# GATE1's product split around the scores, and PEER's query weight ahead of GATE2's in the queue

**Trace summary.** The page is one execution under the profiler, slowest core; times in us unless marked ns, Lnnn a source line. Parts: engine busy times, 40 slices in busy tenths (PEclk is TensorE's granted clock), DMA queues, the critical chain, the costliest instruction groups (busy, mean ns, idle before and its releaser), DMA issues.

```text
span 270.9 us, 2937 instructions; the slowest of 8 cores (260.0 to 270.9 us)
## 1 busy us (share of the span) xinstructions
PE 159.3 (59%) x1146; PEld 93.9 (35%) x1146; DVE 133.0 (49%) x302; ACT 43.7 (16%) x72; POOL 98.2 (36%) x111
## 2 busy tenths in 40 slices
PE   6295999498976948999768340000000557636851
PEld 3155976377665735464425110000000104201110
DVE  2247577885965473215202993099999710000004
ACT  1234153215050121610114002000000020000000
POOL 4188530705152000000000677447777645560000
PEclk9996559989977975599975975555555555985575
DMA  6999999999999999934999999999999999999700
GB/s 178 300 304 347 320 350 323 349 326 344 332 341 346 339 340 342 326 119 128 288 312 341 283 332 300 295 333 318 325 321 345 325 294 336 312 317 374 308 21 19
DMA packets 14272, 80.27 MB, mean 296 GB/s; under 512 B 1897, under 2 KB 2345, under 8 KB 11058
## 3 DMA queue, kind: packets, MB, share of 16 engines
q1 hardware_dynamic: 4608, 46.16, 51.5%
q0 software_dynamic: 9344, 33.62, 37.7%
q10 hardware_dynamic: 306, 0.30, 0.4%
HBM read 79.95 MB, written 0.13 MB: 296 GB/s over the span
## 4 chain that ended last, share of the span: by engine, by line
DVE 36%; PE 21%; DMA 20%; another core or an unknown queue 6%; issue 6%; POOL 6%; ACT 3%; SPq 1%; POOLq 0%; DVEq 0%; ACTq 0%
DVE experts L724 13%; DMA experts<-peer_v,ids 8%; PE PS L817 7%; DMA slot<-wmid 6%; DMA slot<-ada 6%; DVE acc L515 6%; POOL experts L351 6%; PE PS L889 4%; PE PS L803 3%; DVE win_lo L521 2%; PE PS L795 2%; DVE hT_lo L559 2%; PE PS L745 1%; PE PS L930 1%
## 5 line engine op out<-in xcount | busy, mean ns | idle before, releaser
L997 PE MATMUL PS<-experts,wsel 128*32 128x256 f32 x256 | 34.4, 571 | 71.8 <-issue 65.5
L351 POOL DMA_INDIRECT experts<-peer_u,ids x32 | 30.4, 951 | 82.9 <-DVE ids L677 67.8
L997 PEld LDWEIGHTS PS<-experts,wsel 128*32 128x32 f32 x256 | 9.4, 135 | 96.8 <-issue 78.1
L724 DVE CUSTOM_DVE_ANT_0 experts<-experts,PS 128x1024 f32<-128x1024 f32 x32 | 36.7, 1215 | 0.0
L351 POOL DMA_INDIRECT experts<-peer_v,ids x32 | 30.5, 953 | 16.5 <-issue 8.8
L338 POOL TENSOR_TENSOR win_lo<-slot,win_hi 128x1024 fp32r<-128x1024 f32 x8 | 20.1, 2508 | 34.1 <-ACT win_hi L388 34.0
L817 PE MATMUL PS<-win_hi,hT_hi 128*128 128x512 f32 x48 | 22.5, 470 | 6.7 <-DVE win_lo L521 6.0
L515 DVE SCALAR_TENSOR_TENSOR acc<-slot,csil,acc 128x512 f32<-128x512 f32 x28 | 21.1, 752 | 1.0
L732 DVE TENSOR_TENSOR hq<-PS,gate 128x256 f32<-128x256 f32 x1 | 0.4, 425 | 42.9 <-PE PS L997 42.9
L817 PE MATMUL PS<-win_hi,hT_lo 128*128 128x512 f32 x48 | 21.4, 446 | 0.0
L889 PE MATMUL PS<-slot,csilr 128*32 128x256 f32 x256 | 19.0, 454 | 4.1 <-DMA slot<-wmid 4.1
(11 more groups left out here) (183 smaller groups left out, 218.3 us busy)
## 6 DMA issues: line engine op xcount, KB each, us to landing
slot<-wmid SPq DMA_DIRECT2D x11, 2048.0 KB, 22.9
slot<-win SPq DMA_DIRECT2D x8, 1280.0 KB, 37.0
slot<-ada SPq DMA_DIRECT2D x4, 2048.0 KB, 32.6
slot<-wmid SPq DMA_DIRECT2D x2, 1024.0 KB, 15.0
hn<-x SPq DMA_DIRECT2D x2, 512.0 KB, 4.8
skT<-skt SPq DMA_DIRECT2D x1, 512.0 KB, 12.7
experts<-peer_u,ids POOLq DMA_INDIRECT x32
experts<-peer_v,ids POOLq DMA_INDIRECT x32
```

The source lines that it names most:

```text
L351: pool.indirect_dma_start(expert(n), None, peer_u if n < GATHERS else peer_v, bass.IndirectOffsetOnAxis(ap=ids[:, r:r + 1], axis=0))\
L724: dve.tensor_tensor_reduce(out=u, in0=u, in1=PS[:, 2048:3072], scale=1.0, scalar=0.0, op0=ALU.mult, op1=ALU.add, accum_out=dots[:, n:n + 1 ...
L997: last = mm(quad(2, 0, j), wsel3[:, n, :], expert(GATHERS + n)[:, QC * j:QC * j + QC], start=n == 0, stop=n == GATHERS - 1)
```

**Starting point.**

| | us |
|---|---|
| time, median of 3 runs (lowest, highest) | 271.69 (271.48, 272.22) |
| the profiled execution, first to last instruction on the slowest core | 270.9 |
| the same on the fastest core | 260.0 |
| PE busy | 159.3 |
| DVE busy | 133.0 |
| POOL busy | 98.2 |
| ACT busy | 43.7 |

**Task.**

```python
mod = silu(c) @ w_ada + b_ada
shift1, scale1, gate1, shift2, scale2, gate2 = split(mod, 6)
h = normalize(x) * (1 + scale1) + shift1
proj = h @ w_in + b_in                       # fourier 256 | q 768 | k 768 | v 768
mix = concat([fourier(proj), attention(q, k, v)]) @ w_out + b_out
x = layer_norm(ALPHA * x + (1 + gate1) * mix, ln1_gain, ln1_bias)
h = normalize(x) * (1 + scale2) + shift2
q = h @ w_peer_q                             # 8 heads x 2 halves x 64
sub = q . peer_subkeys                       # top 16 of 128 in each half, then top 16 of the 256 sums
ids, gates = top experts, softmax of their sums
act = gelu(peer_u[ids] . h)
y = sum(gates * act * peer_v[ids])
x = layer_norm(ALPHA * x + (1 + gate2) * y, ln2_gain, ln2_bias)
```

**Modification.** PEERQ's and GATE2's places in the numbering and in the packed weights are exchanged: GATE2 now belongs to slots 0 and 1, PEERQ to slots 2 and 3. SyncE still asks for PEERQ first, now after `pe_gate`; the sub-keys `skT` follow PEERQ instead of SHIFT2, and GATE2 is last, after `pe_z`. GATE1's product is made in two halves (chunks 0 to 3 after the first two turned key blocks, chunks 4 to 7 behind the scores) in bank 1 instead of bank 6. The matmul that opens OUT's sum with its bias row moves ahead of the value products, into bank 5. On ScalarE a load of the Exp table comes early, the exponentials stand ahead of the copy of the Fourier part, and the Sqrt table load moves behind the copies of the turned probabilities. VectorE takes up GATE2's factor behind the dots instead of ahead of them.

```diff
--- before.py
+++ after.py
@@ -198,7 +198,7 @@
         ADA, WIN = [0, 2, 4, 6], [1, 3, 5, 7]
-        OUT, GATE1, SCALE2, SHIFT2, PEERQ, GATE2 = 8, 10, 12, 14, 16, 18
+        OUT, GATE1, SCALE2, SHIFT2, GATE2, PEERQ = 8, 10, 12, 14, 16, 18
         ada3 = [piece[n][:, :].rearrange("p (k n) -> p k n", k=KD) for n in ADA]
@@ -254,7 +254,8 @@
             sp.dma_start(const[:, :], table).then_inc(in_table, 16)
-            for n in range(20):
+            for n in (*range(16), PEERQ, PEERQ + 1, GATE2, GATE2 + 1):
                 slot = piece[n % 8]
@@ -262,12 +263,12 @@
                     sp.wait_ge(pe_win, (n - 8) // 2 + 1)
-                if n in (16, 17):
+                if n == PEERQ:
+                    sp.wait_ge(pe_gate, 1)
+                if n == GATE2:
...
                     sp.wait_ge(pe_z, 1)
-                if n in (18, 19):
-                    sp.wait_ge(pe_gate, 1)
                 if n in ADA:
@@ -278,7 +279,7 @@
                     sp.dma_start(slot[:, 0:4096], wmid[n - 8]).then_inc(in_piece[n], 16)
-                if n == SHIFT2:
+                if n == PEERQ + 1:
@@ -416,6 +417,7 @@
             act.activation(qz3[64:128, 2, :], bank(7, 128, 256)[64:128, :], ACT.Copy).then_inc(qz_ok, 1)
+            act.activation(eps[:, 1:2], eps[:, 0:1], ACT.Exp)
             act.wait_ge(pe_v, 1)
@@ -425,23 +427,23 @@
             act.activation(keyT3[:, 2:4, :], bank(6).rearrange("p (n t) -> p n t", n=2), ACT.Copy).then_inc(kT_act, 1)
+            for i in range(NI):
+                act.wait_ge(smax_ok, i + 1)
+                act.activation(prob3[:, i, :], prob3[:, i, :], ACT.Exp, bias=smax[:, 3 + i:4 + i],
+                               accum_out=ssum[:, i:i + 1]).then_inc(exp_ok, 1)
             act.wait_ge(pe_mixa, 1)
...
             for i in range(NI):
-                act.wait_ge(smax_ok, i + 1)
-                act.activation(prob3[:, i, :], prob3[:, i, :], ACT.Exp, bias=smax[:, 3 + i:4 + i],
-                               accum_out=ssum[:, i:i + 1]).then_inc(exp_ok, 1)
-            act.activation(eps[:, 1:2], eps[:, 0:1], ACT.Sqrt)
-            for i in range(NI):
                 act.wait_ge(pe_pT, i + 1)
...
                     .then_inc(pT_ok, 1)
+            act.activation(eps[:, 1:2], eps[:, 0:1], ACT.Sqrt)
             root()
...
             act.wait_ge(pe_mod2, 1)
-            act.activation(mod2[:, :], bank(0), ACT.Copy).then_inc(mod2_ok, 1)
+            act.activation(mod2[:, :], bank(2), ACT.Copy).then_inc(mod2_ok, 1)
             act.wait_ge(h2T_ok, 1)
@@ -600,9 +602,9 @@
             dve.wait_ge(pe_gate, 1)
-            link(dve.tensor_scalar(gate1[:, :], bank(6, 0, QC), 1.0, None, ALU.add))
+            link(dve.tensor_scalar(gate1[:, :], bank(1, QC, 2 * QC), 1.0, None, ALU.add))
             dve.wait_ge(pe_z, 1)
-            link(dve.tensor_tensor(hq[:, :], bank(3, 0, QC), gate1[:, :], ALU.mult))
+            link(dve.tensor_tensor(hq[:, :], bank(5, QC, 2 * QC), gate1[:, :], ALU.mult))
             link(dve.scalar_tensor_tensor(x1[:, :], xqs[:, :], ALPHA, hq[:, :], ALU.mult, ALU.add))
@@ -698,9 +700,6 @@
-            dve.wait_ge(pe_gate, 2)
-            link(dve.tensor_scalar(gate2[:, :], bank(3, 0, QC), 1.0, None, ALU.add))
-            link(dve.tensor_scalar(x1[:, :], x1[:, :], ALPHA, None, ALU.mult))
             dve.wait_ge(gexp_ok, 2)
@@ -726,6 +725,9 @@
             weights(1)
+            dve.wait_ge(pe_gate, 2)
+            link(dve.tensor_scalar(gate2[:, :], bank(3, 0, QC), 1.0, None, ALU.add))
+            link(dve.tensor_scalar(x1[:, :], x1[:, :], ALPHA, None, ALU.mult))
@@ -861,23 +863,7 @@
-            def key_pairs(pairs, b, tiles):
-                for n in pairs:
-                    for t in tiles:
-                        last = flip(bank(b, (n % 2) * S + 128 * t, (n % 2) * S + 128 * t + 128),
-                                    keys3[:, t, 128 * n:128 * n + 128])
-                last.then_inc(pe_kT, 1)
-            pe.wait_ge(rope_k, 1)
-            key_pairs((0, 1), 0, (0,))
-            pe.wait_ge(rope_k, 2)
-            key_pairs((0, 1), 0, (1,))
-            pe.wait_ge(rope_q, 1)
-            pe.wait_ge(zt_ok, 1)
-            key_pairs((2, 3), 6, (0, 1))
-            key_pairs((4, 5), 3, (0, 1))
-            def quad_product(first, left, n, a, done=None, opening=None, chunks=range(KD)):
+            def quad_product(first, left, n, a, done=None, opening=None, chunks=range(KD), opened=False):
@@ -887,13 +873,33 @@
                         last = mm(quad(n, a, j), left(k), mid3(first + k // 4)[:, k % 4, QC * j:QC * j + QC],
-                                  start=k == 0 and opening is None, stop=k == KD - 1, skip_group_check=True)
+                                  start=k == 0 and opening is None and not opened, stop=k == KD - 1,
+                                  skip_group_check=True)
                 if done is not None:
...
+            def key_pairs(pairs, b, tiles):
+                for n in pairs:
+                    for t in tiles:
+                        last = flip(bank(b, (n % 2) * S + 128 * t, (n % 2) * S + 128 * t + 128),
+                                    keys3[:, t, 128 * n:128 * n + 128])
+                last.then_inc(pe_kT, 1)
+            pe.wait_ge(rope_k, 1)
+            key_pairs((0, 1), 0, (0,))
+            pe.wait_ge(csilr_ok, 1)
+            pe.wait_ge(v_ok, 1)
+            quad_product(GATE1, by_cond, 1, QC, None, R_GATE1, chunks=range(4))
+            pe.wait_ge(rope_k, 2)
+            key_pairs((0, 1), 0, (1,))
+            pe.wait_ge(rope_q, 1)
+            pe.wait_ge(zt_ok, 1)
+            key_pairs((2, 3), 6, (0, 1))
+            key_pairs((4, 5), 3, (0, 1))
@@ -912,15 +918,16 @@
-            pe.wait_ge(csilr_ok, 1)
-            pe.wait_ge(mixa_ok, 1)
-            quad_product(GATE1, by_cond, 6, 0, pe_gate, R_GATE1)
+            quad_product(GATE1, by_cond, 1, QC, pe_gate, chunks=range(4, KD))
             for i in range(NI):
...
+            mm(bank(5, QC, 2 * QC), sel4, row_open[0:4, R_BOUT:R_BOUT + QC], start=True, stop=False,
+               skip_group_check=True)
             for i in range(NI):
@@ -931,8 +938,9 @@
+            pe.wait_ge(mixa_ok, 1)
             pe.wait_ge(mix_ok, 1)
-            quad_product(OUT, lambda k: mixT3[:, k, :], 3, 0, pe_z, R_BOUT)
+            quad_product(OUT, lambda k: mixT3[:, k, :], 5, QC, pe_z, opened=True)
@@ -940,11 +948,11 @@
-            quad_product(SCALE2, by_cond, 0, 0, chunks=range(3))
+            quad_product(SCALE2, by_cond, 2, 0, chunks=range(3))
             stats_of_quads(1)
-            quad_product(SCALE2, by_cond, 0, 0, chunks=range(3, KD))
+            quad_product(SCALE2, by_cond, 2, 0, chunks=range(3, KD))
             stats_of_quads(2)
-            quad_product(SHIFT2, by_cond, 0, QC, pe_mod2)
+            quad_product(SHIFT2, by_cond, 2, QC, pe_mod2)
             pe.wait_ge(mod2_ok, 1)
@@ -1069,7 +1077,7 @@
     ada1 = np.ascontiguousarray(first.reshape(KD, 128, 4, 2 * QC).transpose(2, 1, 0, 3)).reshape(4, 128, -1)
-    mats = [w_out[0], ada[:, 2 * D:3 * D], ada[:, 4 * D:5 * D], ada[:, 3 * D:4 * D], w_peer_q[0], ada[:, 5 * D:6 * D]]
+    mats = [w_out[0], ada[:, 2 * D:3 * D], ada[:, 4 * D:5 * D], ada[:, 3 * D:4 * D], ada[:, 5 * D:6 * D], w_peer_q[0]]
     wmid = np.ascontiguousarray(np.stack(mats).reshape(6, 2, 4, 128, D).transpose(0, 1, 3, 2, 4)).reshape(12, 128, -1)
```

More of the change, by code:

```diff
@@ L861, in _, with by_cond @@
                 last.then_inc(pe_win, 1)
+            def quad_product(first, left, n, a, done=None, opening=None, chunks=range(KD), opened=False):
+                if opening is not None:
+                    mm(bank(n, a, a + QC), sel4, row_open[0:4, opening:opening + QC], start=True, stop=False,
+                       skip_group_check=True)
+                for k in chunks:
+                    if k % 4 == 0:
+                        pe.wait_ge(in_piece[first + k // 4], 16)
+                    for j in range(NJ):
+                        last = mm(quad(n, a, j), left(k), mid3(first + k // 4)[:, k % 4, QC * j:QC * j + QC],
+                                  start=k == 0 and opening is None and not opened, stop=k == KD - 1,
+                                  skip_group_check=True)
+                if done is not None:
+                    last.then_inc(done, 1)
+            def by_cond(k):
+                return csilr3[:, k, :]
             def key_pairs(pairs, b, tiles):
```

**Estimate beforehand.** The prediction took the kernel as bound by its transfers, with DMA engines full except from 117 to 126 us. 8.4 us idle less 1 gave 7.4; 271.7 - 7.4 = 264.3 us, 8 times in 10 between 261 and 268.

**Effect.** Faster: a run takes 3.1% less time than it did.

| | before | after |
|---|---|---|
| time, median of 4 runs, us | 271.59 | 262.87 |
| lowest and highest, us | 270.40, 272.22 | 261.40, 264.70 |
| the profiled execution: its own time, us | - | 264.70 |
| span of its slowest core, us | 270.9 (core 2) | 262.9 (core 7) |
| mean span of its eight cores, us | 266.2 | 259.4 |

The ratio is 0.969, with a 95% interval of 0.964 to 0.974: 8.7 us less by the medians.

A forecast was written before the change was run, and what follows sets the result against it.

The forecast's parts named there:

- the idle queue was the gain (8.4 us less 1): DMA queue, 117 to 126 us: about 8.4 us idle would be filled, less 1 us for a remaining gap.
- the exchange of the weights' places is what gains: PEER's query weight, asked for after GATE1's product instead of OUT's, goes out near 112 us, so the gap closes.
- the weight is just there when its input comes: Query product: its weight is just there when its input comes near 130 us; first ids near 143 against 150.15.
- the query product's input comes about 5 us earlier: Query product's input: about 5 us earlier, near 130 us, with half of GATE1's product moved and the table load avoided.
- ScalarE's table load is a term of its own: Softmax on ScalarE: it no longer meets the 1.28 us table load.
- GATE2's factor behind the dots counts nothing: VectorE's dots: moving GATE2's factor behind them lets them start earlier, but a backlog not set by VectorE remains; counted nothing.
- half of GATE1 ahead of the scores delays them by 0.5 to 1 us: Scores on TensorE: start perhaps 0.5 to 1 us later, because half of GATE1 now lies ahead of them.
- a smaller hole stays: DMA queue near 143 us, where filling transfers end and first ids come: perhaps 1 us of gap remains.
- The way to the other side: Gathers: 295 instead of 324 GB/s through shared memory, 10.2 us more, 274.5 us in all; slower was given 0.04.

**Why the prediction was right in its time and its sum was not.**

The measured 262.87 us lie 1.4 us under the forecast of 264.3. The main cause of the 8.7 us is that the first expert ids come earlier, because the new order of work on the engines brings the end of OUT's product, and with it the input of the query product (h times PEER's query weight), 7.9 us forward: with the order of work alone the kernel took 264.43 us, with the slots and requests alone 269.97. The gathers that the ids start, and the end of the kernel, follow them unchanged. In the profiled executions the first gather came at 147.7 us on average before and at 140.2 after, and the mean span ended 118.5 and 119.1 us behind it; in the six variants this distance was 117.1 to 118.6 us. Over 56 core spans of the profiled executions, span and first gather have a correlation of 0.88 and a slope of 0.89 us per us.

- **That the idle queue was the gain (8.4 us less 1).** This step failed as a reason, though its number came near. The hole did close (DMA share from 117 to 126 us 0.07, then 0.96). But with the slots and requests alone exchanged it closed too (0.88), and the kernel took 269.97 us. And with GATE2's 4.2 MB left out of the queue altogether, which is 12.9 us at 325 GB/s, the kernel took 261.5 us, only 1.4 less, with a queue that was nearly empty (share 0.16) from 132 to 142 us. So the end does not follow from the sum of the bytes. What the hole did was to delay one transfer: PEER's query weight landed at 142.04 us before and at 132.38 after. Counted from the last product with W_in that is 8.7 us earlier, near the 8.4 of idle queue. The ids need both this weight and the query product's input, and the gain comes only when both are early. That the sum of one of them hit the time is in part luck.
- **That the exchange of the weights' places is what gains.** It closes the hole, but so does the new order of work. With the exchange of slots and requests alone the kernel took 269.97 us against 271.56 (ratio 0.996, interval 0.992 to 1.000). With the new order of work alone it took 264.43 us (0.973). There OUT's product ended at 114.5 us instead of 124.2, so even its old signal let the request out at 115.3, as the queue began to run dry, and the share from 117 to 126 us was 0.97. Asked for 7.4 us earlier still, with the whole change, the weight landed 1.5 us earlier.
- **That the weight is just there when its input comes.** This missed by some us. In the kernel after, the query product could start at 126.5 us, and its last quarter waited until 132.4. On six of the eight cores TensorE waited 0.9 to 2.5 us for that last part. So the bytes ahead of this weight in the queue do still set the ids on most cores.
- **That the query product's input comes about 5 us earlier.** This term was too small: OUT's product ended 8.9 us earlier, and the query product could start at 126.5 us, where I had said 130 (before: 135.4). Of the 8.9 us, 1.0 were there before the first changed matmul, as the core of the profile after had reached the last product with W_in that much earlier; 7.9 are the change's. The parts that I had named, half of the 6.21 us product (3.1) and the 1.28 us table load, less 0.5 to 1 us of delay, come to 3.4 to 3.9 us, so even the 5 us were not worked out. And the durations were those at half clock. The stretch from the key turns to the end of GATE1's product shrank from 15.2 us (100.61 to 115.82) to 6.6 (100.37 to 107.02). Of these 8.6 us, about 4.7 are work moved ahead or a wait gone (half the product 3.1, its opening 1.2, the wait for the Fourier copy 0.4), and about 3.8 are the clock: scores 2.79 to 1.50, Fourier part 1.92 to 1.08, the other half of the product 3.1 to 1.9, key turns 1.95 to 1.48. This division goes by durations of the two slowest cores; no run changed the clock alone.
- **The clock.** Before, TensorE waited 2.7 us between the key turns and then had short pieces with waits between them; half of GATE1's product now fills that wait. The clock still falls there: it is 0.50 from 98 to 100 us in both profiles, and this half of the product takes 3.4 us. But it is back at 1.00 from 102 to 104 us after, ahead of most of the scores, where before it stayed at 0.50 until 114. With the product whole again the scores took 2.79 us, the clock was again 0.50 from 100 to 107 us, and the kernel took 268.1 us. In all three kernels with the product whole (the one before, the one with the slots exchanged alone, and this one) the scores took 2.79 us on every core read. With the product split they took 1.50 us on all eight cores of the kernel with the new order alone, and on six of the eight with the whole change (1.78 and 1.79 on the other two, at a granted clock of 0.81). The Trainium skill, "TensorE: Matmul & The Clock Gate", section "Part 1: The HAM clock gate", says that the array runs at half rate by default and that activity releases it; by that rule the trace agrees, with 0.50 and 1.00 in the same stretch of two kernels.
- **That ScalarE's table load is a term of its own.** The forecast took it off the chain as 1.28 us, without a sum. In the kernel before, it ran beside GATE1's product, and TensorE turned the probabilities at 115.75 us without a wait; it can reach the chain only once the product behind the scores is shorter. With ScalarE's old order alone put back into the changed kernel the kernel took 268.2 us, as much as with the product whole. The wait for the probabilities that came back is 1.02 us; OUT's product ended 3.6 to 6.6 us later on the four cores read. On core 6, 5.0 of its 6.6 us are longer durations at the lower clock (turns of the probabilities 0.88 to 1.36 us, value products 2.78 to 4.79, OUT's product 3.66 to 6.18). The Trainium skill, "ScalarE: Activation LUTs", section "What ACT_TABLE_LOAD costs", gives about 1283 ns for the load and 1380 ns for a drain with it. The trace has 1.28 us for the load, and the first exponential 0.01 us behind it at 109.59, the copy ahead having ended 0.03 us before the load: no drain shows here, and the measurement decides.
- **That GATE2's factor behind the dots counts nothing.** Right: with it back ahead of the dots the kernel took 262.22 us, although VectorE then waited there for 10.83 us on one core.
- **That half of GATE1 ahead of the scores delays them by 0.5 to 1 us.** Too much: counted from the last product with W_in, the scores start 9.1 us behind it on the slowest core after and 8.9 before, so 0.2 us later. The last eight key turns do start about 0.9 us later, and the clock gives most of it back.
- **That a smaller hole stays.** Smaller than measured: 1 us was forecast, and there are 1.5 us of idle queue at 142 to 146 and about 1 more around it, from 132 to 150. The way to the other side, gathers at 295 GB/s, did not come: they moved 317 to 331 GB/s from 160 to 230 on the slowest core.

Of the new order, two parts were taken back one at a time, GATE1's split and ScalarE's order; either one taken back leaves a ratio of 0.982 or 0.984 instead of 0.969. That is not a half for each: OUT's product, which the whole change ends 21.8 us behind W_in's last product on most cores, ends 29.3 to 29.5 us behind it on three of four cores without the split and 25.4 to 28.4 without ScalarE's new order, against 29.7 on most cores before. So without the split the early input is all but lost, and what the average core still gains, 2.4 us, is near the 2.1 that the slots and requests alone gave it. That the slowest core keeps more than with those alone (ratio 0.982 against 0.996) is not explained. In both cases TensorE has a wait again, after which it runs at the lower clock on some or all of the cores read.

**What to carry to other kernels.**

When a full queue has a hole in it, ask what the work behind the hole waits for, and count two arrivals: that of the transfer which the hole delays, and that of the other operand. Here the hole could be closed with almost no gain (269.97 us), because the other operand was as late as before. Bytes that stand behind the needed transfer may cost nothing (4.2 MB left out gained 1.4 us, not resolved). Asking earlier for a transfer that then stands in a full queue moved its landing little (7.4 us earlier, landed 1.5 us earlier). Before durations of a short chain of matmuls are added up, look at the granted clock of that stretch: filling a wait ahead of it with other products may shorten every piece behind it. Compare the cores of one execution, too, and from a common point of the program: part of the spread between them is there before the stretch in question.

**What the runs showed of the hardware.**

Within one execution of the kernel before, six cores had a granted clock of 0.50 to 0.59 from 107 to 115 us and two had 0.97 and 1.00. From the start of the last product with W_in to the end of OUT's product it was 29.65 to 29.74 us on the six and 27.8 on the two: 1.9 us go with the level of the clock in that stretch. The two issued their first gather at 142.6 us and ended at 260.0 and 261.4; the six issued it at 146.8 to 152.8 and ended at 263.8 to 270.9. Of the 6.8 us between the averages of these gathers, 2.8 were there at W_in's last product already, and the other 2.1 lie between the end of OUT's product and the gather, where the query weight lands. In the kernel after, seven cores issued the first gather at 138.1 to 141.0 us, and the one whose clock was 0.65, 0.77 and 0.59 from 100 to 107, 107 to 115 and 115 to 123 us issued it at 146.4.

With ScalarE's old order put back, a wait of 1.02 us ahead of the turned probabilities and the value products was followed by the lower clock on two cores and not on two others of the same execution. So the time of a kernel like this can't be had from the length of the wait alone.
